# Modulated rows of tiles 3 to 7 made row-wise in float32, rounded once and turned by DMA transposes

**Trace summary.** One profiled execution on the slowest core, in us unless ns is written; L12 is line 12 of the kernel. 1 busy time (PEld: TensorE's weight loads), 2 busy tenths in 40 slices (PEclk: granted clock), 3 DMA queues, 4 the chain that ended last, 5 costly groups with the idle time before them and its releaser, 6 DMA issues.

```text
span 1390.7 us, 21307 instructions; the slowest of 8 cores (1383.2 to 1390.7 us)
## 1 busy us (share of the span) xinstructions
PE 1347.4 (97%) x6630; PEld 645.1 (46%) x6630; DVE 759.3 (55%) x1284; ACT 594.8 (43%) x926; POOL 355.0 (26%) x320
## 2 busy tenths in 40 slices
PE   4999999999999989999999999999999999999997
PEld 0445555545565534444444444444444444444443
DVE  5166744424555565377268357537638627736734
ACT  0244444427677744336135225324423513613533
POOL 0412300007676233033033013104203303303301
PEclk9899999999999999999999999999999999999999
DMA  9989999636879779466468367457457637645733
GB/s 277 319 263 191 202 169 203 160 102 130 166 137 150 187 199 195 155 234 215 174 191 263 127 221 258 152 186 234 160 178 238 217 125 239 214 179 200 255 124 150
DMA packets 109950, 269.01 MB, mean 193 GB/s; under 512 B 6288, under 2 KB 74256, under 8 KB 92432
## 3 DMA queue, kind: packets, MB, share of 16 engines
q1 hardware_dynamic: 67856, 234.09, 51.6%
q0 software_dynamic: 16640, 16.78, 12.0%
q10 hardware_dynamic: 25344, 16.78, 3.9%
HBM read 248.75 MB, written 50.33 MB: 215 GB/s over the span
## 4 chain that ended last, share of the span: by engine, by line
PE 86%; DMA 6%; SPq 3%; DVE 3%; issue 2%; ACT 0%; POOL 0%; DVEq 0%; ACTq 0%; POOLq 0%
PE ps L334 51%; PE ps L342 8%; PE ps L505 7%; PE ps L367 7%; PE ps L463 6%; DMA sb_R<-scr_a 3%; PE ps L473 2%; DMA sb_xn<-x 2%; PE ps L326 2%; SPq L1338 2%; DMA sb_wb<-scr_w 1%; SPq L1340 1%; PE ps L356 1%; DVE sb_S L931 1%; DVE sb_small L750 0%
## 5 line engine op out<-in xcount | busy, mean ns | idle before, releaser
L334 PE MATMUL ps<-sb_hT,sb_wb 128*128 128x512 bf16 x2560 | 579.4, 380 | 2.7 <-DMA sb_wb<-scr_w 2.4
L334 PEld LDWEIGHTS ps<-sb_hT,sb_wb 128*128 128x128 bf16 x2560 | 250.8, 98 | 307.1 <-issue 9.4
L334 PE MATMUL ps<-sb_hT,sb_glu_all 128*128 128x512 bf16 x896 | 198.4, 379 | 0.9 <-ACT sb_hT L526 0.9
L1201 POOL TENSOR_TENSOR sb_S<-sb_S,sb_sq 128x512 f32<-128x512 f32 x56 | 81.5, 1455 | 461.5 <-ACT sb_sq L632 458.4
L334 PEld LDWEIGHTS ps<-sb_hT,sb_glu_all 128*128 128x128 bf16 x896 | 87.6, 98 | 102.1 <-issue 2.8
L1213 POOL TENSOR_TENSOR sb_t32a<-sb_ys,sb_meanB 128x512 f32<-128x512 bf16 x64 | 83.6, 1315 | 187.5 <-DVE sb_meanB L970 99.2
L505 PE MATMUL ps<-sb_s,sb_wb 128*128 128x512 bf16 x512 | 121.5, 379 | 5.0 <-DVE sb_s L921 5.0
L1112 POOL TENSOR_TENSOR sb_small<-sb_small 128x1 f32<-128x1 f32 x92 | 56.9, 618 | 268.9 <-DVE sb_small L759 183.6
L463 PE MATMUL ps<-sb_wb,sb_hT 128*128 128x512 bf16 x512 | 122.0, 382 | 0.0
L1061 DVE TENSOR_TENSOR sb_mbt<-ps,sb_sg 128x512 bf16<-128x512 f32 x64 | 44.3, 692 | 142.3 <-PE ps L342 139.6
L342 PE MATMUL ps<-sb_ys,sb_wb 128*128 128x512 bf16 x512 | 120.9, 379 | 0.0
(11 more groups left out here) (112 smaller groups left out, 1452.8 us busy)
## 6 DMA issues: line engine op xcount, KB each, us to landing
sb_wb<-scr_w SPq DMA_DIRECT2D x128, 1024.0 KB, 7.3
sb_xn<-x SPq DMA_DIRECT2D x32, 512.0 KB, 21.4
sb_xf<-x SPq DMA_DIRECT2D x32, 512.0 KB, 11.2
out<-sb_xf SPq DMA_DIRECT2D x30, 512.0 KB, 3.9
scr_w<-w_in POOLq DMA_DIRECT2D x10, 1024.0 KB, 33.8
sb_ada<-w_ada SPq DMA_DIRECT2D x8, 1024.0 KB, 21.2
scr_a<-sb_aTs ACTq DMA_DIRECT2D x16, 512.0 KB, 15.5
sb_R<-scr_a SPq DMA_DIRECT2D x32, 256.0 KB, 7.4
```

What stands on the lines that cost most here:

```text
L334: last = pe.matmul(b[:, :], w[:, kc, (n % 4) * 128:(n % 4) * 128 + 128], h_strip(i, kc), start=(kc == 0), stop=(kc == 7))
L1201: pool.tensor_tensor(out=S2[:, :], in0=S2[:, :], in1=sq[j % 2][:, :], op=ALU.add).then_inc(sem["pool_s2"], 1)
```

**Timings so far.**

| what | value |
|---|---|
| time, median of 3 runs | 1385.42 us (1385.38 to 1387.69) |
| time of the profiled execution | 1392.22 us |
| span of the slowest core in it | 1390.7 us |
| TensorE busy | 1347.4 us, 97% of the span |
| VectorE busy | 759.3 us, 55% |
| ScalarE busy | 594.8 us, 43% |
| GpSimd busy | 355.0 us, 26% |
| granted TensorE clock, mean by core | 0.989 to 0.992 |
| TensorE's part in the chain that ended last | 86% |

**Computes.**

```python
h = RMSNorm(x) * (1 + scale) + shift            # scale, shift, gate = c @ w_ada + b_ada
p = h @ w_in                                    # 8 blocks of 1024 columns
a = p[val] * sigmoid(p[gate])                   # the stage that the change acts in
y_a = (silu(LN(causal_dwconv31(a))) * silu(p[za])) @ w_conv_out
v = LN(gelu(p[v])); s = tril(W_s) v + b_s       # per head, chunks of 128 positions
y_b = (gelu(p[u]) * s * silu(p[zb])) @ w_sgu_out
merged = sigmoid(p[ga]) * y_a + sigmoid(p[gb]) * y_b
out = RMSNorm(x + gate * (merged @ w_o)) * g_final
```

**Change tried.** Tiles 0 to 2 are made as before. For tiles 3 to 7 VectorE multiplies the rows by the inverse root and by a row vector of (1 + scale) * g (`h_scaled`), GpSimd adds a row vector of shift and rounds to bf16 (`add_shift`), and four DMA transposes of 128x1024 in each tile, issued from ScalarE's queue (`turn_rows`), write blocks with the channels on the partitions. ScalarE copies these into the strips of `hT` (`h_strips`). This preparation runs two tiles ahead, so in tile 1 VectorE takes the statistics of tiles 2 and 3. The two row vectors are stored from their column form into DRAM in 4-byte elements and loaded back, repeated over the partitions. They lie where GpSimd's Toeplitz blocks go later, and so the building of the first blocks moves from tile 2 to tile 6. The loads of x for tiles 5 to 7 wait for ScalarE's strips where they waited for TensorE's transposes. Several semaphores are merged.

```diff
@@ -22,7 +22,7 @@
 
 ROW_STATS = 4 * NT * 5 + 1 + 32 * 4 + 4 * (NT - 1) * 5
 
-SEMS = ("ld_const", "ld_wst", "ld_bs", "ld_bgate", "ld_gfin", "ld_y",
+SEMS = ("ld_const", "ld_wst", "ld_bgate", "ld_y",
         "pe_row", "act_row", "pool_cast", "pe_mod", "pe_tr", "pe_gate", "pe_val", "pe_v", "pe_conv", "pe_mix", "pe_zb", "pe_u", "pe_stat",
         "pe_za", "pe_gb", "pe_yb", "pe_ga", "pe_ya", "pe_out",
         "act_xn", "act_vn", "act_hT", "act_sg", "act_v", "act_conv", "act_zb", "act_u", "act_sq", "act_hi", "act_sqrt",
@@ -30,8 +30,8 @@
         "dve_init", "dve_ada", "dve_mod", "dve_hT", "dve_stat", "dve_xn", "dve_aT", "dve_wsm", "dve_cb",
         "dve_gacc", "dve_gate", "dve_wo", "dve_vn", "dve_mix", "dve_sz", "dve_su", "dve_s1", "dve_lo",
         "dve_ln", "dve_lnmul", "dve_ys", "dve_ms", "dve_mb", "dve_merged", "dve_res", "dve_fin",
-        "pool_init", "pool_rstd", "pool_nmr", "pool_toep", "pool_s2", "pool_sub")
-RINGS = (("ld_x", 8), ("ld_gw", 16), ("ld_ada", 8), ("ld_gt", 2), ("ld_w", 2), ("cast", 14), ("st_wo", 2), ("ld_wo", 2),
+        "st_mod", "ld_mod", "dve_xs", "ld_hT", "pool_hrow", "pool_init", "pool_rstd", "pool_nmr", "pool_toep", "pool_s2", "pool_sub")
+RINGS = (("ld_x", 8), ("ld_gw", 16), ("ld_ada", 8), ("ld_gt", 2), ("ld_w", 2), ("cast", 12), ("st_wo", 2), ("ld_wo", 2),
          ("st_a", 4), ("ld_taps", 2), ("ld_R", 4), ("st_y", 4), ("ld_wb", 4), ("ld_xf", 4), ("st_xf", 4))
 
 
@@ -56,10 +56,15 @@
 P1_CASTS = {1: 2, 2: 2, 3: 1, 4: 1}
 P2_CASTS = (0, 1, 3, 4, 5)
 P3_CASTS = 3
+FIRST_ROWS = 3
 
 STREAM = stream_order()
 SLOT = [(0, 2, 3, 1)[n % 4] for n in range(len(STREAM))]
 STREAM_AT = {p: n for n, p in enumerate(STREAM)}
+
+
+def cast_of(k):
+    return k // 2 if k < 4 else k - 2
 
 
 def piece_landed(n):
@@ -109,7 +114,7 @@
         o += [("gate", i, j) for j in range(4)] + [("val", i, j) for j in range(4)]
         o += [("gate", i, j) for j in range(4, 8)]
         for j in range(4, 8):
-            if i < NT - 1:
+            if i + 1 < FIRST_ROWS:
                 o += [("tr", i + 1, 2 * j - 8), ("tr", i + 1, 2 * j - 7)]
             o += [("val", i, j)]
     for g in range(8):
@@ -146,6 +151,8 @@
 def h_ready(i, kc):
     if i == 0:
         return ("act_hT" if kc % 2 == 0 else "dve_hT", kc // 2 + 1)
+    if i >= FIRST_ROWS:
+        return ("act_hT", 4 + 8 * (FIRST_ROWS - 1) + 4 * (i - FIRST_ROWS + 1))
     return ("act_hT", 4 + 8 * (i - 1) + kc + 1)
 
 
@@ -187,6 +194,7 @@
     out_d = nc.dram_tensor("out", [S, D], F32, kind="ExternalOutput").ap()
     scr_w = nc.dram_tensor("scr_w", [16, 128, 8, T], BF16).ap()
     scr_a = nc.dram_tensor("scr_a", [D, PH, NB], BF16).ap()
+    scr_mod = nc.dram_tensor("scr_mod", [2, D], F32).ap()
     scr_y = nc.dram_tensor("scr_y", [D, PH, NB], BF16).ap()
     x_rows = x_d.rearrange("(n p) d -> p n d", p=PH)
     out_rows = out_d.rearrange("(n p) d -> p n d", p=PH)
@@ -197,7 +205,7 @@
             for k in range(count):
                 sem["%s%d" % (base, k)] = stk.enter_context(nc.semaphore("%s%d" % (base, k)))
         base0 = (nc.sbuf_base + 63) // 64 * 64
-        nc.alloc_sbuf_tensor("sb_all", [128, 218 * KB // 4 + 256], F32)
+        nc.alloc_sbuf_tensor("sb_all", [128, 218 * KB // 4 + 320], F32)
 
         def at(name, off, shape, dtype):
             return nc.alloc_sbuf_tensor_at("sb_" + name, shape, dtype, offset=base0 + int(off))
@@ -206,6 +214,8 @@
         ada_st = [at("ada%d" % k, 8 * KB * k, [128, 2048], F32) for k in range(8)]
         s_all = at("s", 64 * KB, [128, 8, 32, 128], BF16)
         xn = [at("xn%d" % k, (96 + 4 * k) * KB, [128, 1024], F32) for k in range(8)]
+        hrow = [at("hrow%d" % k, (96 + 4 * k) * KB, [128, 1024], BF16) for k in range(8)]
+        hcol = [at("hcol%d" % k, (98 + 4 * k) * KB, [128, 8, 128], BF16) for k in range(8)]
         glu_all = at("glu_all", 64 * KB, [128, 4, 8, T], BF16)
         gluw = [glu_all[:, k, :, :] for k in range(4)]
         gate_f = [at("gate_f%d" % k, (112 + 4 * k) * KB, [128, 2, T], F32) for k in range(8)]
@@ -250,7 +260,9 @@
         mbt = [at("mbt0", Z + 42 * KB, [128, T], BF16), at("mbt1", Z + 43 * KB, [128, T], BF16)]
         ident32 = cst[:, 0:128]
         E8 = cst[:, 128:136]
-        maskT = at("maskT", Z + 8 * KB, [128, 128], F32)
+        a_bc = at("a_bc", Z + 8 * KB, [128, 1024], F32)
+        shift_bc = at("shift_bc", Z + 12 * KB, [128, 1024], F32)
+        maskT = at("maskT", Z + 16 * KB, [128, 128], F32)
         cols = at("cols", F + 8 * KB + 544, [128, NCOL + 128], F32)
         ones_bf = at("ones_bf", F + 8 * KB + 1312, [128, 128], BF16)
         ones32 = at("ones32", F + 8 * KB + 1568, [128, 128], F32)
@@ -540,6 +552,19 @@
                 act.activation(out=phases((sg0[j] if i == 0 else sg[j % 4])[:, :]), in_=by_phase(bank("gate", i, j)[:, :]),
                                func=AF.Sigmoid).then_inc(sem["act_sg"], 1)
 
+            def turn_rows(i):
+                for u in range(4):
+                    on.wait_ge("pool_hrow", 4 * (i - FIRST_ROWS) + u + 1)
+                    act.dma_start_transpose(out=hcol[4 * (i % 2) + u][:, :, :],
+                                            in_=hrow[4 * (i % 2) + u][:, :]).then_inc(sem["ld_hT"], 16)
+
+            def h_strips(i):
+                on.wait_ge("ld_hT", 64 * (i - FIRST_ROWS + 1))
+                for u in range(4):
+                    strip = hT[:, :, 16 * (u % 2):16 * (u % 2) + 16, 16 * i + 8 * (u // 2):16 * i + 8 * (u // 2) + 8]
+                    act.activation(out=strip, in_=hcol[4 * (i % 2) + u].ap().rearrange("q k (c n) -> q k c n", n=8),
+                                   func=AF.Copy).then_inc(sem["act_hT"], 1)
+
             def store_a(i, half):
                 on.wait_ge("dve_aT", 8 * i + 4 * half + 4)
                 dst = scr_a.rearrange("(j q) p n -> q j p n", q=128)[:, 4 * half:4 * half + 4, 2 * i:2 * i + 2, :]
@@ -555,6 +580,9 @@
                                func=AF.Copy).then_inc(sem["act_row"], 1)
             for kc in (0, 2, 4, 6):
                 h_out(0, kc)
+            act.dma_start(out=scr_mod.rearrange("k (c q) -> q k c", q=128),
+                          in_=small[:, 8:24].rearrange("q (k c) -> q k c", k=2),
+                          allow_slow_non_contiguous=True).then_inc(sem["st_mod"], 16)
             for i in range(NT):
                 for j in range(4):
                     glu_gate(i, j)
@@ -563,16 +591,20 @@
                 if i == 0:
                     for j in range(4, 8):
                         glu_gate(i, j)
-                if i + 1 < NT:
+                if i + 1 < FIRST_ROWS:
                     for u in range(4):
                         x_scale(i + 1, u)
                 if i > 0:
                     for j in range(4, 8):
                         glu_gate(i, j)
                 store_a(i, 0)
-                if i + 1 < NT:
+                if i + 1 < FIRST_ROWS:
                     for kc in range(8):
                         h_out(i + 1, kc)
+                if FIRST_ROWS <= i + 1 < NT:
+                    h_strips(i + 1)
+                if FIRST_ROWS <= i + 2 < NT:
+                    turn_rows(i + 2)
             store_a(NT - 1, 1)
 
             def v_norm(c):
@@ -779,6 +811,13 @@
                 dve.tensor_scalar(out=xn[b][:, :], in0=xn[b][:, :], scalar1=rstd1[u][:, 0:1],
                                   scalar2=None, op0=ALU.mult).then_inc(sem["dve_xn"], 1)
 
+            def h_scaled(i, u):
+                b = 4 * (i % 2) + u
+                on.wait_ge("ld_mod", 32)
+                on.wait_ge("pool_rstd", xrank[u])
+                dve.scalar_tensor_tensor(out=xn[b][:, :], in0=xn[b][:, :], scalar=rstd1[u][:, 0:1], in1=a_bc[:, :],
+                                         op0=ALU.mult, op1=ALU.mult).then_inc(sem["dve_xs"], 1)
+
             def ada(kc):
                 on.wait_ge("ld_ada%d" % kc, 16)
                 for blk in range(2):
@@ -861,12 +900,12 @@
                                   op1=ALU.add).then_inc(sem["dve_hT"], 1)
             for i in range(NT):
                 if i == 1:
-                    on.wait_ge("ld_wst", 32)
+                    on.wait_ge("ld_wst", 64)
                     dve.tensor_tensor(out=wsTm[:, :, :], in0=wst_f.ap().rearrange("p (h t) -> p h t", h=8),
                                       in1=maskT[:, :].unsqueeze(1).to_broadcast([128, 8, 128]),
                                       op=ALU.mult).then_inc(sem["dve_wsm"], 1)
                 if i == 2:
-                    on.wait_ge("ld_bs", 16)
+                    on.wait_ge("ld_wst", 64)
                     for h in range(8):
                         on.wait_ge("pe_mod", 2 + h // 4)
                         b3 = bank("mod", 0, 1 + h // 4)[:, (h % 4) * 128:(h % 4) * 128 + 128]
@@ -875,21 +914,28 @@
                                                  op0=ALU.mult, op1=ALU.add).then_inc(sem["dve_cb"], 1)
                 if i == 4:
                     gate_rows()
-                nxt = i + 1 < NT
-                if nxt:
```

(72 more changed lines are left out.)

**Predicted.** The prediction took TensorE to bound the first phase: 1385.4 us, less 17.4 for the transposes, plus 10 of waits (about 5, 3 and 2), gives 1378.0 us, 8 times in 10 between 1367 and 1394 us.

**Effect.** The edit cost 3.2% of the run time.

The changed kernel takes 1433.26 us (median of four executions; 1386.56 us for the kernel before beside it). The ratio is 1.0319, 95% interval 1.0267 to 1.0372: slower by 3.2%, where 0.5% faster was forecast. The profiled execution took 1426.15 us with a span of 1424.6 us on its slowest core, 33.9 us more than the 1390.7 us of before.

What follows compares the result with a forecast made beforehand.

Steps and rivals of the forecast that it cites:

- TensorE bounds the first phase, and the transposes' 17.4 us leave the end: First phase: float32 transposes leave always-busy TensorE, 3.5 us a tile, 17.4 us over five tiles, if the new chain keeps up.
- About 3 us for banks that VectorE empties late, and late x of tile 3: First phase: TensorE loses about 3 us in tile 1 to late-emptied banks; x of tile 3 is issued only near 94 us.
- 2 us for the start: DMA-bound start: 2 us lost for the store in 4-byte elements and the 1 MB of row vectors.
- The transposes land like the store of a, 15.5 us: First phase, chain to hT: DMA transposes queue behind traffic at DMA share 0.94 and should land in 15.5 us.
- About 5 us of standing at tile 3, and room from tile 5 on: First phase: TensorE stands about 5 us at tile 3, its hT due near 148 us; loads have room from tile 5.
- The strongest way to the other side: slow transposes, near 1405 us: First phase: transposes take some 33 us a tile against 27.6, losing 5.4 us on five tiles; chance of slower overall 0.23.

**Why the prediction was wrong.**

The main cause of the 3.2% is the DMA transposes in flight together with the weight casts (DMA copies in DRAM, each from 2 MB of float32 weights to 1 MB of bf16) that GpSimd starts in tiles 1 to 4. With the casts taken out of these tiles and the change otherwise whole, the second phase began at 306.8 us instead of 338.5 us (31.7 us, median of the eight cores). Moving the casts away moves the same point of the kernel before by 3.4 us only. And with the same spread of the casts in both kernels the change costs 0.7% (two intervals that overlap), not 3.2%. The second cause is the store of 8 KB in 4-byte elements: with it left out as well, the second phase began at 291.5 us, 15.3 us earlier still. The second phase of the kernel before began at 306.3 us. Step by step:

| kernel | start of the second phase, us |
|---|---|
| the kernel before | 306.3 |
| the change without its store, casts out of the way | 291.5 (-14.8) |
| with the store | 306.8 (+15.3) |
| with the casts where they were | 338.5 (+31.7) |

The first step holds two things, the change and the casts' new place. Against the kernel before with its casts spread behind the first phase (302.9 us), the late casts' 291.5 us are 11.4 us ahead, and the same spread's 293.7 us are 9.2 us ahead: that is the change's own gain there.

Point by point:

- **TensorE bounds the first phase, and the transposes' 17.4 us leave the end.** Right in kind, smaller in size. With casts and store out of the way the first phase ended 14.8 us earlier, 9 to 11 us of it the change's own. The waits of the next point are some 3 us more than in the kernel before, so 14 us would be left of the 17.4; where the other 3 to 5 us went, no trace here shows. With the casts alone out of the way TensorE ran 287 matmuls in 61.95 us, 27.6 us a tile, as the prediction counted. It was right as a gain that is to be had, not as one that the whole kernel got.
- **About 3 us for banks that VectorE empties late, and late x of tile 3.** Right in kind and near in size: with store and casts out of the way TensorE's waits in the first phase were 2.6 us for the scaled x, 1.7 and 0.4 for VectorE's banks and 1.5 for a sigmoid (2.7 us in all in the kernel before). VectorE's product took 1.3 us in the median and 3.3 at the most, and GpSimd's addition 2.35 us, against the 1.3 to 2.8 and 2.6 us that were priced.
- **2 us for the start.** This term was mis-sized. The store was issued at 46.1 us and landed 44.5 us later. Its 2,048 elements became about a packet each (48,528 packets on ScalarE's queue with it, 46,464 without). While they were in flight, from 60 to 80 us, busy DMA engines moved 204 to 219 GB/s on the eight cores, and 312 to 328 without the store, so x of tile 1 came late: TensorE waited 14.3 us for scaled x against 1.8 in the kernel before and 5.8 without the store. Then SyncE's in-order queue, which also brings the mask, the gates' weights and x of tile 3, stood from 81.5 to 90.7 us until they had landed. When the store was left out the kernel gave back 13 us (1429.5 to 1416.8 us; 17 us by the ratios to the kernel before, 1.0319 and 1.0195). Its second phase began 9.3 us earlier, and with the casts away 15.3 us earlier. The prediction priced the bytes and not the packets, and didn't follow who waits beside and behind the store.
- **The transposes land like the store of a, 15.5 us.** This is the step that failed most. The median came out at 15.3 us, but the step priced a landing and no issue. One issue held ScalarE's in-order queue for 3.3 us in the median and 17.1 at the most, against 0.47 us for a plain copy of the same 256 KB, and in tile 4 three of them took 35.84 us, with the sigmoids that empty TensorE's banks behind them. Together the four issues of tile 4 took 34.6 to 57.8 us on the eight cores, and 8.8 to 13.1 us with the casts away. TensorE waited 31.6 us for sigmoids. And the spread of the landings counted, 3.1 to 38.0 us, more than their middle.
- **About 5 us of standing at tile 3, and room from tile 5 on.** Mis-sized by the same step. TensorE stood 8.5 us for hT of tile 3 and then, in the same tile, 19.6 us for its first sigmoid (no work on VectorE, ScalarE and GpSimd from 180 to 200 us). In tile 5, where room had been counted on, it stood another 10.4 us.
- **The strongest way to the other side: slow transposes, near 1405 us.** Near to what happened, with too small a price. It counted a steady rate of 33 us a tile, which no row gave, and left out the issue and the casts; what happened was a queue that stood for 36 us while two casts ran beside it, and a clock granted at 0.74 of full speed around the gap, which together with the other slow stretches made the 896 matmuls of the phase cost 203.5 us instead of 198.4.

Is it ScalarE's stand or the traffic? In the larger part the traffic. With the same transposes issued from SyncE's queue no sigmoid was waited for, but TensorE stood once for 35.1 us for hT, and the time fell only from 1429.5 to 1420.9 us (13 us by the ratios), with the second phase 4.8 us earlier. The loads of SyncE's queue then stand behind the transposes, so how much is ScalarE's stand stays open. With plain copies instead of transposes (nothing turned) it fell to 1407.0 us, and the second phase began 17.0 us earlier: beside these casts the transposes themselves, not the longer chain, are 17 to 25 us (25 by the ratios to the kernel before, 1.0319 and 1.0139). Plain copies without the store took 1391.8 us, and there too the second phase began at 306.2 us, where with real transposes and the casts away it began at 291.5 us. So the casts seem to cost some 15 us beside plain copies too. This is an estimate (306.2 - 291.5), as plain copies without the casts were not run. One way is in the trace: GpSimd now has a part in each tile of hT, and its queue stood 20.39 us before the second of two casts. In the kernel before, four of these casts landed after 34 to 71 us and nothing in the first phase waited for them.

The Trainium skill says in "Advanced Engine Details and Errata", section X-Bar Transpose (TRN2), that on trn2 transposes by DMA are as fast as regular ones. For the median landing without the store this case agrees, 8.7 us against 8.6 us for plain copies. For the issue (a median of 1.87 us against 0.47 us) and for the longest landing (35.7 us against 23.0 us) it does not, and TensorE's waits for sigmoids and hT come from these two. The ScalarE queue's packets show the difference: 46,464 with transposes and 28,224 with plain copies, (46,464 - 28,224) / 20 = 912 more for each 256 KB. The Trainium skill asks in "DMA: Bandwidth & Descriptors", section Specifications, for transfers of at least 512 B and names a read-modify-write below; the 4-byte store, 44.5 us for 8 KB, points the same way, though no run here tells the read-modify-write from the mere number of packets.

What stays open: moving the casts did not give a faster kernel. With three of them in tiles 6 and 7 and the rest one by one behind, the convolution's loads came 26.2 us late (1429.8 us), and the kernel before was not run with this placement; spread over the second phase they cost the kernel before 2.0% by themselves. Measured against that control the change costs 0.7%, and without its store it is 0.5% ahead (1.0152 / 1.0204), which its wide interval does not tell from nothing. Whether a place for the casts exists that keeps the gain of the first phase is not shown. Why packets of a transpose and of a cast slow each other in the DMA engines, no trace here shows.

**What to carry to other kernels.**

Work that moves from an engine to DMA has two prices, the landing and the issue, and the issue is paid by whatever stands behind it in that engine's in-order queue; look for what else is in flight in exactly those tiles, casts above all, before calling a share of 0.94 passable. Count packets, not bytes: 8 KB in 4-byte elements took 44.5 us to land here, 512 KB of a row vector 6.2 to 18.1 us, and the small packets slowed what ran beside them. And when background transfers are moved out of a stage to heal it, run the kernel before with the same move, or the cost at the new place is taken for that of the change.

**What the runs showed of the hardware.**

- A DMA transpose of 128x1024 in bf16 took 1.23 us to issue at the least, a plain copy 0.47 us. The longest issue on each of the eight cores was 15.6 to 25.7 us with weight casts in tiles 1 to 4 and 5.0 to 7.6 us with these started late.
- Full DMA engines may move little: a share of 1.41 with 113 GB/s in a window with transposes and casts, where the kernel before moved 174 GB/s at a share of 0.94 from 120 to 151 us.
- A store of 8 KB in 4-byte elements took 44.5 us to land in full DMA engines (47.8 to 49.2 us in four other runs), and beside it they moved 204 to 219 GB/s from 60 to 80 us, in place of 312 to 328 without it.
- The float32 product of VectorE on 128x512 that took 3.1 us each in the kernel before, beside GpSimd's Toeplitz blocks (four products from 136.1 to 148.5 us, four blocks from 135.6 to 148.0), takes 0.7 us where these are elsewhere. From the timeline of the kernel after:

```profile
209.40 2.73 DVE L846 SCALAR_TENSOR_TENSOR sb_gateb<-sb_gt_f,sb_cols,sb_gateb 128x512 f32<-128x512 f32 x4
```
